# A hybrid decoder step on 8 cores: the S5 prefix as sums over tokens, with a table of state powers

### What is the reference?

```python
h = rmsnorm(x, g_mix); z = h @ w_in
u = z[..., 0:512]                    # 32 groups of 16 channels
# branch A (S5): one complex diagonal state of 64 per group
bu = einsum('nlgh,gph->nlgp', u, bbar)          # complex
x_t = abar * x_{t-1} + bu_t                     # per group and state
y5 = Re(C x_t) + d_skip * u
o5 = gelu(y5) * sigmoid(gelu(y5) @ w_s5_glu)
# branch B (GLA): 4 heads, S_t = diag(alpha_t) S_{t-1} + k_t^T v_t, o_t = q_t S_t
x = x + (sigmoid(gate_s5) * (o5 @ w_s5_br) + sigmoid(gate_gla) * (o_gla @ w_gla_br)) @ w_out
x = x + relu(rmsnorm(x) * g_ffn @ w_ff1) ** 2 @ w_ff2
y = rmsnorm(x) * g_final
```

### What does the change do?

u of the prefix is now computed with tokens on the partitions (x is the stationary side), is copied out of PSUM by ScalarE with the scale of its token, and stays on chip. A table of the first 128 powers of each state is built by VectorE, turned by TensorE and used as the stationary side: one matmul per group sums 128 tokens of each of 4 tiles (2 in the last batch). VectorE multiplies that by the input weights, adds over the 16 channels, multiplies with powers by tile and adds over tiles. Only the own u goes through DRAM, during the last block. The table of input weights for own chunks is built by VectorE instead of GpSimd, staged, stored to DRAM and loaded back over the power table. x lives in 12 slots instead of two buffers of 8. The own projection moves ahead of the last block's prefix projection.

```diff
-TREE = 5
-SEGS = CPRE >> TREE
+SQUARES = 8
+TILES = TPRE // P
+XSLOTS = 12
+BATCHES = ((0, 1), (2, 3), (4, 5), (6,))
...
+T_TABLES = {1: (0, 1, 2, 3), 2: (4, 5, 6, 7)}
+B_TABLES = {3: (0, 1, 2, 3), 4: (4, 5, 6, 7)}
+SUMS = {3: 0, 4: 1}
...
-            pool.wait_ge(tables_ready, 1)
-            tt(pbr, pr, br, ALU.mult)
-            tt(pb_tmp, pi, bi, ALU.mult)
...
+            def token_sums(b, j):
+                groups, tiles_in = sum_shape(b)
+                job, n = ("e", b, j), tiles_in * S5_GROUP
+                pe.wait_ge(tt_read, 8)
+                for q in range(2):
+                    pre_is_read(pe, ("u", BATCHES[b][-1], q))
+                pre_free(job)
+                for y in range(groups):
+                    g = groups * j + y
+                    last = pe.matmul(pre_out(job, 512)[:, n * y:n * (y + 1)], bt[:, g, :, :].rearrange("p q n -> p (q n)"),
+                                     u_tok[b % 2][:, 0:tiles_in, S5_GROUP * g:S5_GROUP * (g + 1)], start=True, stop=True)
+                last.then_inc(pre_done, 1)
...
+            for i in range(LAST):
+                projections(i)
+                if i:
+                    key_sums(i - 1)
+                else:
+                    inputs(0, range(6))
+                turn_gates(i)
+                for n in B_TABLES.get(i, ()):
+                    table(("tb", n))
+                inputs(i, range(4) if i else range(6, KT))
+                logits(i)
+                if i:
+                    inputs(i, range(4, KT))
+                suffix_sums(i)
+                for n in T_TABLES.get(i, ()):
+                    table(("tt", n))
+                if i in SUMS:
+                    for j in range(4):
+                        token_sums(SUMS[i], j)
...
+            projections(LAST)
+            key_sums(LAST - 1)
+            turn_gates(LAST)
+            own_inputs(0)
+            own_inputs(1)
+            logits(LAST)
+            token_sums(2, 0)
+            token_sums(2, 1)
+            own_inputs(2)
+            own_inputs(3)
+            suffix_sums(LAST)
+            token_sums(2, 2)
+            token_sums(2, 3)
+            inputs(LAST, range(KT))
...
-            for m in range(KS):
-                resident(("u", m), P * m, P)
-            for m in range(2):
-                resident(("k", m), S5_WIDTH + P * m, P)
+            resident(("k", 0), S5_WIDTH, P)
+            token_sums(3, 0)
+            resident(("k", 1), S5_WIDTH + P, P)
             resident(("a", 0), UKA - RANK, RANK)
-            key_sums(BLOCKS - 1)
+            token_sums(3, 1)
+            key_sums(LAST)
+            pre_free(("fold", 0))
+            pe.wait_ge(fold_ready, 1)
...
-            for g in range(S5_GROUPS):
-                pe.matmul(ps[:, 3 + g % 4, 0:n], lhs, u_own[:, g, :], start=True, stop=True)
-                pe.matmul(ps[:, 3 + g % 4, n:CALL], lhs, u_pre[:, g, :], start=True, stop=True).then_inc(e_done, 1)
+            for x in range(4):
+                for y in range(8):
+                    g = 2 * (8 * (x // 2) + y) + x % 2
+                    last = pe.matmul(ps[:, 3 + x, CE * y:CE * (y + 1)], bt[:, g, :, :].rearrange("p q n -> p (q n)"), u_own[:, g, :],
+                                     start=True, stop=True)
+                last.then_inc(e_done, 1)
...
+            def weigh(b, j):
+                groups, tiles_in = sum_shape(b)
+                src = pre_out(job, 512).rearrange("p (g n h) -> p g n h", g=groups, n=tiles_in)
+                for x in range(2):
+                    last = tt(out[x], src, weights_in[:, x, some, :].unsqueeze(2).to_broadcast(wide), ALU.mult)
+                last.then_inc(pre_read[pre_bank(job)[0]], 1)
+                for x in range(2):
+                    dve.reduce_sum(tile_sum[:, x, some, 0:tiles_in], out[x], axis=mybir.AxisListType.X)
...
+            for i in range(LAST):       # VectorE
+                if i:
+                    low_x(i + 1, range(4))
+                    low_xr(i)
+                else:
+                    low_x(1)
+                gate_logs(i)
+                if i:
+                    low_x(i + 1, range(4, KT))
+                else:
+                    low_xr(0)
+                keys(i)
+                if i == 0:
+                    table_source()
+                if i == 1:
+                    zero_order_hold()
+                    tile_powers()
+                if i == 2:
+                    input_table(0)
+                if i == 3:
+                    input_table(1)
+                if i in SUMS:
+                    for j in range(4):
+                        weigh(SUMS[i], j)
+                    gather_tiles(SUMS[i])
...
-            point, next_level = 0, 0
-            for a, z in TREE_PARTS:
-                dve.wait_ge(e_read, 2 * z)
-                for x in range(TREE):
-                    ...
-                        tt(odd, odd, tmp, ALU.add)
-                        if point in LEVEL_AFTER:
-                            level_in(next_level)
-                            next_level += 1
...
             for k in range(1, SCAN_LEN):
                 step(out, by_seg[:, :, :, :, k], 0, e_seg[:, :, :, :, k], local_tmp, (SCAN_SEGS,))
-                if k == 2:
-                    level_in(5)
-                if k == 4:
-                    level_in(6)
-                    low(CHUNK_OF["gs", 5][0])
+                if k in (2, 5):
+                    level_in((2, 5).index(k))
...
             for k in range(SCAN_SEGS):
                 step(carry[:, :, :, k + 1], carry[:, :, :, k], 1, local_end[:, :, :, k], one)
+                if k == 1:
+                    level_in(2)
+            level_in(3)
...
+                if n % 2:
+                    level_in(4 + n // 2)
+            level_in(6)
+            low(CHUNK_OF["gs", 5][0])
```

More of the change, by code:

```diff
@@ L84 @@
 POOL_LOWS = [_x for _x in range(POOL_FROM, CHUNK_OF["out", 7][0] + 1) if _x not in _dve]
-DENSE = ([("u", m) for m in range(KS)] + [("k", 0), ("k", 1), ("a", 0), ("q", 0), ("q", 1), ("z", 0), ("z", 1)]
+DENSE = ([("k", 0), ("k", 1), ("a", 0), ("q", 0), ("q", 1), ("z", 0), ("z", 1)]
          + [("r", m) for m in range(4)] + [("gs", m) for m in range(KT)] + [("gg", m) for m in range(KT - 1)]
@@ L105, with _add @@
 PRE_JOBS = []
-TABLES = {2: (0, 1, 2), 3: (3, 4, 5), 4: (6, 7)}
-SS_BLOCK = 5
-for _i in range(BLOCKS):
-    PRE_JOBS += [("u", _i, m) for m in range(KS)]
-    PRE_JOBS += [("tp", n) for n in TABLES.get(_i, ())]
-    if _i == SS_BLOCK:
-        PRE_JOBS += [("ss", 0)]
+PRE_BANK = {}
+def _add(job, bank):
+    PRE_JOBS.append(job)
+    PRE_BANK[job] = (bank, sum(b == bank for b, _ in PRE_BANK.values()))
+T_TABLES = {1: (0, 1, 2, 3), 2: (4, 5, 6, 7)}
+B_TABLES = {3: (0, 1, 2, 3), 4: (4, 5, 6, 7)}
+SUMS = {3: 0, 4: 1}
+SS_BLOCK = 5
+LAST = BLOCKS - 1
+for _i in range(LAST):
+    for _n in B_TABLES.get(_i, ()):
+        _add(("tb", _n), _n % 2)
+    for _q in range(2):
+        _add(("u", _i, _q), _q)
+    for _n in T_TABLES.get(_i, ()):
+        _add(("tt", _n), _n % 2)
+    if _i in SUMS:
+        for _j in range(4):
+            _add(("e", SUMS[_i], _j), _j % 2)
+    if _i == SS_BLOCK:
+        _add(("ss", 0), 0)
+for _m in range(KS):
+    _add(("own", _m), _m % 2)
+    if _m % 2:
+        for _j in range(2):
+            _add(("e", 2, _m - 1 + _j), _j)
+for _q in range(2):
+    _add(("u", LAST, _q), _q)
+for _job in (("e", 3, 0), ("e", 3, 1), ("fold", 0)):
+    _add(_job, 1)
+BANK_USES = [sum(b == x for b, _ in PRE_BANK.values()) for x in range(2)]
 PRE_AT = {job: n for n, job in enumerate(PRE_JOBS)}
 V_MIX, V_FFN, V_FIN, V_GLA, V_ALL = 0, 8, 16, 24, 25
-TREE_PARTS = ((0, 5), (5, PAIRS))
-LEVEL_AFTER = (11, 12, 14, 17)
 LOG_EXP = "natural_log_exp_and_others"
@@ L403, in _ @@
                 load(n)
[L405 to L414, removed]
+            groups = u_dram.rearrange("m (a h) j c -> (m a) h j c", h=S5_GROUP)
             sp.wait_ge(u_pad, 1)
             for m in range(KS):
[L417 to L420, removed]
+                pre_is_read(sp, ("own", m))
+                sp.dma_start(u_dram[m], u_half[:, m, :, :]).then_inc(u_stored, 16)
+            sp.wait_ge(u_stored, 16 * KS)
             for j in range(J):
[L422 to L427, removed]
+                sp.dma_start(u_own[S5_GROUP * j:S5_GROUP * (j + 1), :, :], groups[:, :, j, :].rearrange("g h c -> h g c")
+                             ).then_inc(u_loaded, 16)
+            for n in range(RAWS, NCHUNK):
+                if n == V0 + 4:
+                    sp.wait_ge(state_ready, 1)
+                    sp.dma_start(st[:, 3, :, :], glast_d).then_inc(st_landed, 16)
                 if n == CHUNK_OF["bs", 0][0]:
@@ L480, in channel_sums @@
                 last.then_inc(sq_summed, 1)
+            pre_is_done(pool, ("e", 1, 3))
+            pool.memset(u_half[:, :, DEC_SEQ:J, COWN:COWN + 1], 0.0)
+            pool.memset(u_half[:, :, 0:DEC_SEQ, COWN + 1:COWN + 2], 0.0).then_inc(u_pad, 1)
             pool.wait_ge(sq_ready, 1)
```

(178 more changed lines are left out.)

391 lines of the change are left out of this document (168 added, 223 removed).

### Where does the old version spend its time?

One profiled execution on the slowest core, in us unless ns is written; L12 is line 12 of the kernel. 1 busy time (PEld: TensorE's weight loads), 2 busy tenths in 40 slices (PEclk: granted clock), 3 DMA queues, 4 the chain that ended last, 5 costly groups with the idle time before them and its releaser, 6 DMA issues.

```text
span 743.8 us, 12361 instructions; the slowest of 8 cores (729.7 to 743.8 us)
## 1 busy us (share of the span) xinstructions
PE 657.6 (88%) x4898; PEld 631.6 (85%) x4898; DVE 465.0 (63%) x790; ACT 348.5 (47%) x637; POOL 210.1 (28%) x120
## 2 busy tenths in 40 slices
PE   3897499999999968995886779989899999999995
PEld 3897489999999967994785769889899999999995
DVE  5369954663451354549998891097777877645443
ACT  5672065365551424772225244674555656543431
POOL 0006700000200298219994260346650000000000
PEclk9899599999999987559787789999999999999998
DMA  7530062622126998000154330144556566666551
GB/s 214 178 114 1 0 188 97 176 63 103 57 85 82 175 140 187 30 1 28 29 80 99 114 114 29 57 171 144 164 169 213 178 186 183 188 181 183 180 176 58
DMA packets 45691, 89.59 MB, mean 120 GB/s; under 512 B 15633, under 2 KB 26818, under 8 KB 44610
## 3 DMA queue, kind: packets, MB, share of 16 engines
q1 hardware_dynamic: 45394, 88.25, 44.3%
q0 software_dynamic: 240, 0.56, 0.3%
HBM read 82.03 MB, written 5.59 MB: 118 GB/s over the span
## 4 chain that ended last, share of the span: by engine, by line
PE 53%; DVE 25%; DMA 7%; SPq 7%; ACT 3%; DVEq 3%; issue 2%; POOL 0%; ACTq 0%
PE ps L598 14%; PE ps L600 13%; PE ps L599 13%; DVE f_ue L1349 8%; PE ps L784 4%; SPq L408 3%; DMA f_c<-xpR 3%; DVE r_ub L1460 3%; DVE f_g L1349 2%; DVE step_tmp L1349 2%; DMA u_scratch_b<-f_ue 2%; SPq L400 1%; DMA f_c<-xpT 1%; DVE f_j L1349 1%; PE ps L783 1%
## 5 line engine op out<-in xcount | busy, mean ns | idle before, releaser
L1349 DVE TENSOR_TENSOR r_w<-f_raw,r_w 128x1024 fp32r<-128x1024 f32 x76 | 97.4, 1284 | 93.2 <-ACT r_w L977 92.8
L977 ACT ACTIVATE r_w<-f_raw 128x1024 fp32r<-128x1024 f32 x108 | 113.2, 1051 | 67.7 <-PE ps L600 36.6
L599 PE MATMUL ps<-r_ub,r_w 128*128 128x260 f32 (+1 forms) x480 | 136.5, 284 | 0.0
L598 PE MATMUL ps<-r_h,r_w 128*128 128x260 f32 (+1 forms) x328 | 100.7, 307 | 22.2 <-DVE r_w L1349 19.1
L451 POOL TENSOR_TENSOR r_w<-f_raw,r_w 128x1024 fp32r<-128x1024 f32 x32 | 81.5, 2552 | 79.8 <-ACT r_w L977 79.8
L599 PE MATMUL ps<-r_h,r_w 128*128 128x260 f32 (+1 forms) x328 | 97.8, 298 | 0.0
L600 PE MATMUL ps<-r_h,r_w 128*128 128x260 f32 (+1 forms) x328 | 97.6, 298 | 0.0
L598 PE MATMUL ps<-r_c,r_w 128*128 128x260 f32 x320 | 91.4, 286 | 3.3 <-DVE r_c L1349 2.2
L599 PEld LDWEIGHTS ps<-r_ub,r_w 128*128 128x128 f32 x480 | 92.1, 192 | 0.3
L600 PE MATMUL ps<-r_c,r_w 128*128 128x260 f32 x320 | 90.3, 282 | 0.0
L599 PE MATMUL ps<-r_c,r_w 128*128 128x260 f32 x320 | 90.3, 282 | 0.0
(11 more groups left out here) (263 smaller groups left out, 1592.0 us busy)
## 6 DMA issues: line engine op xcount, KB each, us to landing
f_raw<-wpack SPq DMA_DIRECT2D x108, 512.0 KB, 4.0
f_c<-xpR SPq DMA_DIRECT2D x14, 512.0 KB, 6.2
f_c<-xpT SPq DMA_DIRECT2D x6, 1024.0 KB, 9.1
u_scratch_b<-f_ue SPq DMA_DIRECT2D x4, 520.0 KB, 12.1
f_ue<-wuka_d SPq DMA_DIRECT2D x8, 256.0 KB, 11.4
u_scratch_a<-f_ue SPq DMA_DIRECT2D x4, 512.0 KB, 9.8
f_ub<-u_scratch_a SPq DMA_DIRECT2D x8, 256.0 KB, 12.9
f_ub<-u_scratch_b SPq DMA_DIRECT2D x8, 192.0 KB, 9.4
```

What stands on the lines that cost most here:

```text
L598: pe.matmul(out, ah, bh, start=first, stop=False, skip_group_check=shared)
L599: pe.matmul(out, ah, bl, start=False, stop=False, skip_group_check=shared)
L977: return act.activation(out, src, ACT.Copy, **kw)
L1349: return dve.tensor_tensor(out, a, b, op)
```

### What were the times without the change?

| | |
|---|---|
| time, median of 3 runs | 742.91 us (741.38 to 784.36) |
| span of the profiled execution, slowest core | 743.8 us (cores 729.7 to 743.8) |
| PE busy | 657.6 us, 88% |
| DVE busy | 465.0 us, 63% |
| ACT busy | 348.5 us, 47% |
| POOL busy | 210.1 us, 28% |
| chain that ended last | PE 53%, DVE 25%, DMA 7%, SPq 7% |

### Did it help?

Change in run time: +3.6%.

| | before | after |
|---|---|---|
| time, median | 746.03 us (4 runs, 741.38 to 784.36) | 770.38 us (4 runs, 769.97 to 782.11) |
| ratio to before | 1 | 1.0365, 95% interval 1.0304 to 1.0426 |
| span of the profiled execution | 743.8 us | 768.5 us |
| PE busy | 657.6 us | 667.4 us |
| DVE busy | 465.0 us | 446.6 us |

What follows compares the result with a forecast made beforehand. TensorE bounds the prefix; in the middle it starves behind VectorE's tree at a low clock. Plus 38 us in the prefix, minus 8 idle, 34 products, 7 held-up weights, 25 idle and clock: 743 - 36 = 707 us, range 680 to 738.

Steps and rivals of the forecast that it cites:

- What TensorE would have to do more in the prefix: Prefix, where TensorE never pauses between blocks after 92 us: added products and table transposes lengthen the run, 22 and 8 us.
- 22 us for the products: Prefix, TensorE: 32 small f32 products for each of four batches, estimated at 0.2 us each at full clock.
- 8 for table transposes: Prefix, TensorE: eight more table transposes cost 8 us.
- Two banks for four pieces: Prefix: TensorE waits for VectorE's weighing of the product pieces, 8 us, with VectorE working from slack of half a block.
- The clock: Middle, granted clock 0.61 to 0.82: 25 us return from the 28 us idle and the low clock, 330 to 440 us.
- The idle time at 66 to 92 us: Before the full prefix: 8 of 13.5 us idle go; low halves of x there run beside a busy GpSimd.
- The middle: Starved TensorE behind VectorE's tree: minus 34 us for products, 7 for held-up weights, 25 for idle time and low clock.
- The strongest way to the other side: VectorE's table and weighing stall the prefix 35 us more, clock falls, GpSimd's masks and scan hold the middle: 765 us; slower 0.09.

### Why was the prediction wrong?

The prediction was 707 us (680 to 738), faster; the kernel takes 770.4 us, against 746.0 before.

**The main cause.** The change moved the prefix sum from the middle, where TensorE was starved, into the prefix, where it had been full, and there it costs more than the middle gives back: the prefix became 83.5 us longer and all that follows 58.8 us shorter. About half of the 83.5 us is more work for TensorE (42.5), the other half its idle time (41.0). The prediction had no more idle time at all: it set 8 us of new waits against 8 us of old ones that would go. With the same work and three changed orders (ScalarE squares the own x at the start of its block, VectorE weighs ahead of its input table, and ahead of three weight halves) the prefix shortened by 30.0 us and the kernel took 746.9 us, ratio 1.0004 to before (0.9965 to 1.0043). With the sums left out as well it took 721 us, ratio 0.9683. So these waits make the difference between slower and even, and the cost of the sums keeps it from being faster. Against the forecast of 36 us less, the span grew by 24.7: of these 60.7 us apart, 41.0 are the idle time, 12.5 the size of the work and 7.2 the middle and the rest.

**What TensorE would have to do more in the prefix: mis-sized.** The prediction had 22 us for the products and 8 for table transposes; the trace has 38.2 us (27.5 and 10.7) and 5.2 (9.8 against 4.6). Three things lie between 22 and 38. The sum was off in itself: four batches of 32 products at the estimated 0.2 us are 25.6 us (22 would be 112 products). A product took 0.23 us, which makes 29. The rest is the low clock: 16 products behind a wait of 8.4 us, 16 behind one of 6.5 and 8 behind one of 0.8 took 7.1, 7.0 and 3.7 us, twice what they take at the full clock, which makes 8.6 us more. The 16 products ahead of the wait of 8.4 us, and the 16 behind it:

```profile
150.70:154.50 3.80, 3.76 (x34) 3.60 (x32) 2.19 (x4) 2.42 (x5) 0.00 (x0) 1.00 0.71 269
162.80:169.90 7.10, 7.08 (x33) 7.10 (x34) 6.38 (x10) 0.00 (x0) 0.00 (x0) 0.50 0.00 0
```

The estimate of 0.2 us had been scaled from a pass of 224 columns. With a quarter of the columns 16 products took 3.8 us as well, so between 16 and 64 columns the price is that of the product. Each product is two pairs of load and matmul, 114 ns a pair at the full clock. The Trainium skill, on the page "TensorE: Matmul & The Clock Gate", section "LDWEIGHTS (loading the stationary operand)", has the load's time go by the columns of the stationary side; by its formula 128 of them are an estimate of 107 ns. The trace is near that at the full clock and at twice of it, 220 ns a pair, at the low one. That the load sets the pace fits both, and wasn't tested by itself.

**The waits: the step that failed most.** "Two banks for four pieces make TensorE wait there, 8 us." With the banks as they are and the three orders changed, TensorE waits 2.6 us at these pieces over all. What wasn't counted were waits by place in an engine's program: 12.7 us for GpSimd's sum of squares, which ScalarE started last in its block, 8.4 us behind the second half of the input table, which had moved from GpSimd to VectorE, 6.5 us behind weight halves for which VectorE itself stood idle, and 15.1 us near the start (told below). Added up by engine, TensorE's waits in the prefix for VectorE grew from 27.8 to 51.0 us, for GpSimd from nothing to 12.7 and for ScalarE from 3.0 to 8.0. VectorE has slack over a block, as the prediction said, but not at the moment where TensorE needs it. Its work itself was the smaller part: with all of the weighing left out the kernel took 759.8 us, 10.6 less.

**The clock.** It was counted as a gain of the middle only. The prefix went from 0.95 to 0.89 of the full clock, and its stretches at 1.2 GHz begin in or right behind waits: the 7.1 us of products behind the wait of 8.4 us ran at 0.50, the work from 252 to 256 us, behind the one of 12.7, at 0.51.

**The idle time at 66 to 92 us.** "Minus 8 of the 13.5 us" did not come: the wait for low halves of x, 9.7 us, is gone, but VectorE now makes the powers and squares earlier, ahead of the gates' logarithms, and TensorE waits 15.1 us at 36.5 us instead. The first key sums begin at 97.1 us, before at 95.8.

```profile
PE ps L688 <- DVE f_j L1491: 18.2, 2, 15.1
```

That VectorE was slowed there before by GpSimd's table is borne out: eight low halves of x beside it took 18.5 us, 2.3 us each, and the 32 behind it 481 ns each (both before). After, with no such table on GpSimd, they take 480. The Trainium skill, "SBUF — State Buffer", section "SBUF: two separate sides", has an operation of VectorE with two SBUF inputs and an operation of GpSimd that reads SBUF exclude each other at a shared pair of ports; the durations agree with it.

```profile
71.65 18.47 DVE L1460 SCALAR_TENSOR_TENSOR r_ub<-f_c,vec,r_ub 128x256 fp32r<-128x256 f32 x8
L1460 DVE SCALAR_TENSOR_TENSOR r_ub<-f_c,vec,r_ub 128x256 fp32r<-128x256 f32 x32 | 13.1, 481 | 3.7 <-ACT r_ub L977 3.6
L1694 DVE SCALAR_TENSOR_TENSOR r_ub<-f_c,vec,r_ub 128x256 fp32r<-128x256 f32 x20 | 8.4, 480 | 4.2 <-ACT r_ub L1059 4.1
```

**The middle: right in kind, a little too large.** Forecast were 66 us: 34 for the products, 7 for held-up weights, 25 of idle time and low clock. It gave 57.1: 26.2, 6.2 and 24.7. The products gave less than the busy time of the wide passes, 33.6 us, because these overlap the narrow ones (33.6 and 15.0 us busy, 36.5 together). The waits for low halves of weights there went from 19.1 us to 3.8. The prediction had laid all 32.3 us of such waits behind the tree; 12.7 of them lie in the first 60 us, where there is no tree, and stayed (12.5). GpSimd's masks didn't hold the stretch: TensorE waited 14.5 us for them before and 1.7 after. They begin to, 8.2 us, once the three orders make the prefix shorter. Waits of TensorE before, from 255 to 444 us:

```profile
PE ps L598 <- DVE r_w L1349: 19.1, 4, 11.8
PE ps L823 <- POOL f_j L451: 14.5, 5, 7.7
```

**The strongest way to the other side** was put at 765 us by VectorE stalling the prefix while GpSimd's masks hold the middle. Its first half came: the prefix stalled, 23.2 of the 41.0 us more for VectorE, and the clock fell there. Its second half didn't, since the middle gave back 57.1 us. That 765 lies near the measured 770 is in part luck, as a larger loss in the prefix stood against a larger gain behind it.

**What stays open.** Without the sums and the three waits the kernel took 721 us, and its prefix was still 28.7 us longer than before: 12 us of TensorE work (5 for the second set of table transposes, 5 for the fourteen products that this run kept), and 17 us of idle time, in which the wait of 15 us near the start stands against the 9.7 us for low halves of x that are gone. How much of the wait near the start would return, how much of the 27.6 us of waits each of the orders on VectorE gives back, and what fewer transposes would give, wasn't run; the squares' order alone gave 12.4 us, in one execution.

### What carries over to other kernels?

When work moves from a stage where an engine starves into one where it is full, count it there in full, and then ask for each new hand-over not whether the other engine has slack but what stands ahead of it in that engine's program at that moment. An engine can be idle and still be late, if its next instruction waits for somebody else. A reordering that kept all work was worth 23.5 us here, about as much as leaving the moved sums out (20.7). Price narrow f32 matmuls with a full stationary side by their number: 16 and 64 columns cost the same here.

### What did the runs show of the hardware?

- A product with a 128x128 f32 stationary side takes 0.23 us at the full clock whether 64 or 16 columns move, and 0.44 us at the low clock (7.06 us for 16 products of 64 columns).
- With fewer columns in those products the kernel was 11.5 us slower, and the granted clock was lower behind them at the same pause of TensorE (1.35 and 1.31 us): 0.67 in the own projection instead of 1.00, and 0.85 over the prefix instead of 0.89. TensorE's busy time in the prefix was 13.4 us longer for the same number of matmuls.
- In the kernel before, eight operations of VectorE of a kind that otherwise took 481 ns each took 18.5 us beside GpSimd's operations on 128x2048 elements.
